# The last output tiles: roots and norm weights of two tiles interleaved, three tiles in other PSUM banks, input loads ahead of output stores

## The chip, the cores and the metric

The kernel runs on the 8 cores of one Trainium2 chip, one program on all of them. The metric is the device time in microseconds (us) of the slowest core. TensorE does the matrix products, VectorE (DVE in the profile), ScalarE (ACT) and GpSimd (POOL) the element-wise work, and SyncE (SP) issues transfers.

## The reference, cut to what matters

One layer of a hybrid backbone: an attention branch and a retention branch on the same input, merged by gates, one output projection, and a layer norm over the residual sum. The change touches only the last lines:

```python
m = (ga * oa.astype(F32) + gr * orr.astype(F32)).astype(x.dtype)
out = (m @ p['w_out']).astype(F32)
y = _layernorm(DEEPNORM_ALPHA * x.astype(F32) + gate * out, LN_EPS)
y = (y * p['ln_g'].astype(F32) + p['ln_b'].astype(F32)).astype(x.dtype)
```

## The kernel before

Each core takes 1536 tokens of its own (512 of context, 1024 latent) and 1024 latent ones of its neighbour for keys and values. The program has four stages: start, attention, retention, and the output stage (`pe_out`, `act_out`, `dve_out`, `pool_out`, `sp_out`), of which this document is about the end. Order on every engine is the order of the code; between engines it is set by semaphores.

The output stage has 24 sets. A set is 128 output columns j for 512 tokens (`tg`): four products into PSUM banks 0 to 5, in turn (L1484), two tanh on ScalarE, two combinations on VectorE, and their sum into `mT` on GpSimd (L1599). The last 8 sets (16 to 23) are those of the third group of tokens, and behind each of them goes one output tile, `tile(tt)`. There are 12 output tiles of 128 tokens by 1024 columns, so tiles 0 to 7 run beside sets 16 to 23, and tiles 8 to 11 after the last set. A tile goes this way:

- TensorE multiplies `mT` with the gated output weights, in two halves of 8 products, into banks 6 and 7 (L1469). Each half first waits until the mix of the tile before has read its bank (`z_add`).
- VectorE's `mix` adds alpha times the input tile `X4` (3 buffers) to each half, into `Z` (4 buffers; L1530), then takes the statistics (L1534) and their aggregate (L1536). It waits for the input's load and for the store that last read this `Z`.
- GpSimd's `root` makes 1/sqrt(var + eps) and the bias, in four tiny operations, one waiting for the other (L1573, L1575 the power, L1577, L1579).
- ScalarE's `norm` applies them (L1500).
- GpSimd's `gain` multiplies by the norm weights `ln_g` (L1583).
- VectorE's `shift` adds `ln_b` (L1540).
- SyncE stores the tile to `y` (L1625).

GpSimd runs root and gain of one tile back to back: in set n those of tile n - 17, and after the sets those of tiles 7 to 11. VectorE runs mix of tile tt and then shift of tile tt - 2. SyncE loads input tile tt + 3 when mix tt has read its buffer (L1623), then waits for shift tt and stores tile tt, all in one queue. ScalarE's norms follow the tanh of their set, and after the sets come alone.

Of the kernel before, what the change touches and what calls it, by code (L numbers as in the profile page):

```python
# [10 lines left out]
ALU = mybir.AluOpType  # L11
# [12 lines left out]
ALPHA = (2.0 * 1) ** 0.25  # L24
# [1404 lines left out]
def wg_turn(n):  # L1429

    return n // 2 if n < 16 else n - 8


def set_end(turn):

    return 2 * turn + 1 if turn < 8 else turn + 8


def wg_buffer(turn):

# [12 lines left out]


def pe_out(nc, d, t, s):
    pe = nc.tensor
    PS = t.PS

    def tile(tt):
        W = t.WOc if tt < 4 else t.WOl  # L1460
        if tt == 0:
            pe.wait_ge(s.wo, 16)
        if tt in (0, 4, 8):
            pe.wait_ge(s.g_m, 24 if tt == 8 else 16)
        for hf in range(2):
            if tt:
                pe.wait_ge(s.z_add, 2 * tt + hf - 1)
            for kt in range(8):
                ins = pe.matmul(PS[:, 6 + hf, :], lhsT=t.mT[:, kt, tt * 128:(tt + 1) * 128],  # L1469
                                rhs=W[:, kt, hf * 512:(hf + 1) * 512], start=(kt == 0), stop=(kt == 7))  # L1470
            ins.then_inc(s.o_pe, 1)

    for n, (j, tg) in enumerate(OUT_SETS):
        turn = wg_turn(n)
        W = t.WG[wg_buffer(turn)]
        pe.wait_ge((s.wg_ld0, s.wg_ld1, s.wg_ld2)[wg_buffer(turn)], 16 * wg_count(turn))
# [12 lines left out]
    for tt in range(8, 12):
        tile(tt)  # L1490
# [25 lines left out]
def dve_out(nc, d, t, s):  # L1516
    dve = nc.vector
    PS = t.PS

    def mix(tt):  # L1520
        u = tt % 4
        dve.wait_ge((s.x4_ld0, s.x4_ld1, s.x4_ld2)[tt % 3], 16 * (tt // 3 + 1))
        if tt >= 4:
            dve.wait_ge((s.y_out0, s.y_out1, s.y_out2, s.y_out3)[u], 16 * (tt // 4))
        else:
            dve.wait_ge(s.wo, 16)
        for hf in range(2):
            cols = slice(hf * 512, (hf + 1) * 512)
            dve.wait_ge(s.o_pe, 2 * tt + hf + 1)
            dve.scalar_tensor_tensor(out=t.Z[u][:, cols], in0=t.X4[tt % 3][:, cols], scalar=ALPHA, in1=PS[:, 6 + hf, :],  # L1530
                                     op0=ALU.mult, op1=ALU.add).then_inc(s.z_add, 1)
        for hf in range(2):
            dve.wait_ge(s.z_add, 2 * tt + hf + 1)
            dve.bn_stats(out=t.st6b[u][:, hf, :], in_=t.Z[u][:, hf * 512:(hf + 1) * 512]).then_inc(s.z_st, 1)  # L1534
        dve.wait_ge(s.z_st, 3 * tt + 2)
        dve.bn_aggr(out=t.mvb[u], in_=t.st6b[u]).then_inc(s.z_st, 1)  # L1536

    def shift(tt):
        dve.wait_ge(s.y_g, tt + 1)
        dve.tensor_tensor(out=t.Z[tt % 4], in0=t.Z[tt % 4], in1=t.lnrow[:, 1, :], op=ALU.add).then_inc(s.y_b, 1)  # L1540

    for n in range(24):
        dve.wait_ge(s.g_a, n + 1)
        dve.wait_ge(s.g_pe, 4 * n + 3)
        dve.scalar_tensor_tensor(out=t.ta[n % 2], in0=t.ta[n % 2], scalar=1.0, in1=PS[:, (4 * n + 2) % NB4, :],  # L1545
                                 op0=ALU.add, op1=ALU.mult).then_inc(s.g_ta, 1)
        dve.wait_ge(s.g_r, n + 1)
        dve.wait_ge(s.g_pe, 4 * n + 4)
        dve.scalar_tensor_tensor(out=t.tr[n % 2], in0=t.tr[n % 2], scalar=1.0, in1=PS[:, (4 * n + 3) % NB4, :],  # L1549
                                 op0=ALU.add, op1=ALU.mult).then_inc(s.g_tr, 1)  # L1550
        if n >= 16:
            mix(n - 16)
            if n >= 18:
                shift(n - 18)
    for tt in range(8, 14):
        if tt < 12:
            mix(tt)
        shift(tt - 2)


def pool_out(nc, d, t, s):
    pool = nc.gpsimd
    ld = (s.wo_ld0, s.wo_ld1, s.wo_ld2, s.wo_ld3)

    def scale_wo(kt):
        pool.wait_ge(ld[kt % 4], 16 * (kt // 4 + 1))
        pool.tensor_tensor(out=t.WOc[:, kt, :], in0=t.Z[kt % 4], in1=t.gate_bc[:, 0, :], op=ALU.mult).then_inc(s.wo, 1)
        pool.tensor_tensor(out=t.WOl[:, kt, :], in0=t.Z[kt % 4], in1=t.gate_bc[:, 1, :], op=ALU.mult).then_inc(s.wo, 1)

    def root(tt):  # L1570
        u = tt % 4
        pool.wait_ge(s.z_st, 3 * tt + 3)
        pool.tensor_tensor(out=t.rsb[u], in0=t.mvb[u][:, 1:2], in1=t.eps2[:, 0:1], op=ALU.add).then_inc(s.z_var, 1)  # L1573
        pool.wait_ge(s.z_var, 3 * tt + 1)
        pool.tensor_tensor(out=t.rsb[u], in0=t.rsb[u], in1=t.mhalf2[:, 0:1], op=ALU.pow).then_inc(s.z_var, 1)  # L1575
        pool.wait_ge(s.z_var, 3 * tt + 2)
        pool.tensor_tensor(out=t.nbb[u], in0=t.mvb[u][:, 0:1], in1=t.rsb[u], op=ALU.mult).then_inc(s.z_var, 1)  # L1577
        pool.wait_ge(s.z_var, 3 * tt + 3)
        pool.tensor_tensor(out=t.nbb[u], in0=t.zero1, in1=t.nbb[u], op=ALU.subtract).then_inc(s.z_nb, 1)  # L1579

    def gain(tt):
        pool.wait_ge(s.y_n, tt + 1)
        pool.tensor_tensor(out=t.Z[tt % 4], in0=t.Z[tt % 4], in1=t.lnrow[:, 0, :], op=ALU.mult).then_inc(s.y_g, 1)  # L1583

    pool.wait_ge(s.ln_ld, 16)
    for n, (j, tg) in enumerate(OUT_SETS):
        for turn in range(2, 16):
            old = turn - 2 if turn < 8 else turn - 3
            if turn != 8 and set_end(old) == n - 1:
                pool.wait_ge(s.g_pe, 4 * n)  # L1590
                load_wg(nc, d, t, s, turn)
        if n < 8:
            scale_wo(n)
        if n == 9:
            pool.wait_ge(s.wo, 16)
            load_wg(nc, d, t, s, 8)
        pool.wait_ge(s.g_ta, n + 1)
        pool.wait_ge(s.g_tr, n + 1)
        pool.tensor_tensor(out=t.mT[:, j, tg * 512:(tg + 1) * 512], in0=t.ta[n % 2], in1=t.tr[n % 2], op=ALU.add).then_inc(s.g_m, 1)  # L1599
        if n >= 17:  # L1600
            root(n - 17)
            gain(n - 17)
    for tt in range(7, 12):
        root(tt)
        gain(tt)


def sp_out(nc, d, t, s):
    sp = nc.sync
    sp.dma_start(out=t.lnrow, in_=d.lnrow).then_inc(s.ln_ld, 16)  # L1610
    wov = d.wout.rearrange("(kt p) c -> p kt c", p=128)
    for kt in range(8):
        if kt >= 4:
            sp.wait_ge(s.wo, 2 * (kt - 3))
        sp.dma_start(out=t.Z[kt % 4], in_=wov[:, kt, :]).then_inc((s.wo_ld0, s.wo_ld1, s.wo_ld2, s.wo_ld3)[kt % 4], 16)
    ld = (s.x4_ld0, s.x4_ld1, s.x4_ld2)
    out = (s.y_out0, s.y_out1, s.y_out2, s.y_out3)
    for tt in range(3):
        sp.dma_start(out=t.X4[tt], in_=d.xs[tt * 128:(tt + 1) * 128, :]).then_inc(ld[tt], 16)
    for tt in range(12):  # L1620
        if tt + 3 < 12:
            sp.wait_ge(s.z_add, 2 * tt + 2)
            sp.dma_start(out=t.X4[tt % 3], in_=d.xs[(tt + 3) * 128:(tt + 4) * 128, :]).then_inc(ld[tt % 3], 16)  # L1623
        sp.wait_ge(s.y_b, tt + 1)
        sp.dma_start(out=d.y[tt * 128:(tt + 1) * 128, :], in_=t.Z[tt % 4]).then_inc(out[tt % 4], 16)  # L1625
    for u in range(4):
        sp.wait_ge(out[u], 48)

# [153 lines left out]
```

## Time and profile before

| | |
|---|---|
| median of 3 runs | 1244.4 us (1244.11 to 1258.07) |
| the profiled execution, its own time | 1243.67 us |
| its span, slowest core (the others from 1231.0) | 1242.6 us |
| busy, share of the span: TensorE | 82% |
| VectorE | 44% |
| ScalarE | 46% |
| GpSimd | 31% |

The span runs from the first to the last instruction of the profiled core, core 2. A timeline row gives the start of an instruction (or of several alike in a row) in us from the span's start, how long it took, engine, line, operation, what it writes and reads with shapes, how many, and in brackets the idle time before it and what ended that. Engines: PE TensorE, PEld its weight loads, DVE VectorE, ACT ScalarE, POOL GpSimd, SP SyncE (SPq its queue of transfers). Buffer numbers are left out of names: `s_Z` is any of the four `Z`, and the tile is known by its place in the order.

### The profile page before, as it was taken

To read this page: it belongs to the slowest core of one execution; us is meant where nothing else is said; L and a number is where in the kernel's file an instruction comes from. 1 tells how busy PE (TensorE), PEld (TensorE's weight loads), DVE (VectorE), ACT (ScalarE), POOL (GpSimd) and SP (SyncE) were. 2 spreads that over 40 slices of the span, in tenths; PEclk is the share of its full clock that TensorE was granted. 3 is DMA by queue.
4 is the path that set the end of the run, shared out by engine and by line. 5 is a ranking of instruction groups with operands and counts; after the bars stand their busy time and mean duration, and the time that the engine had idled before them with its cause. 6 is when DMAs were issued, how large, how long until landed. Compare 5 with 4: busy or idle time off the path is not lost.

```text
span 1242.6 us, 26327 instructions; the slowest of 8 cores (1231.0 to 1242.6 us)
## 1 busy us (share of the span) xinstructions
PE 1021.4 (82%) x9205; PEld 642.9 (52%) x9296; DVE 550.1 (44%) x1480; ACT 571.8 (46%) x838; POOL 387.3 (31%) x552
## 2 busy tenths in 40 slices
PE   1355788899999989999987799889988279999993
PEld 1333545556565646465654676666666134444441
DVE  2244464654536363645442234444455311213674
ACT  1344446575565656565657345445555311121221
POOL 3123341331505051423310102222211258423556
PEclk8577899999999999999989899999999679999997
DMA  9995220201102020200020022212200268656954
GB/s 186 174 204 149 84 36 18 36 18 18 28 11 35 19 35 19 36 19 2 18 39 15 2 31 32 31 27 31 31 6 6 52 160 178 95 79 99 160 156 146
DMA packets 58032, 78.24 MB, mean 63 GB/s; under 512 B 5552, under 2 KB 48304, under 8 KB 57648
## 3 DMA queue, kind: packets, MB, share of 16 engines
q0 software_dynamic: 42640, 38.80, 22.5%
q1 hardware_dynamic: 13392, 37.30, 9.2%
q8 instruction: 79, 1.29, 0.4%
q10 hardware_dynamic: 1872, 0.44, 0.2%
q14 instruction: 49, 0.40, 0.1%
HBM read 103.80 MB, written 11.53 MB: 93 GB/s over the span
## 4 chain that ended last, share of the span: by engine, by line
PE 63%; DVE 9%; issue 9%; DMA 8%; ACT 6%; POOL 4%; DVEq 0%; ACTq 0%; POOLq 0%; SPq 0%
PE PS L1484 13%; PE PS L808 10%; PE PS L749 9%; PE PS L1194 8%; PE PS L787 6%; PE PS L746 5%; DMA s_wm<-w_mod 4%; PE PS L1199 3%; DMA s_WG<-wg 3%; ACT s_E L858 2%; DMA s_XT<-xs 2%; PE PS L1469 2%; DVE s_oa L995 1%; POOL s_Z L1583 1%; PE PS L818 1%
## 5 line engine op out<-in xcount | busy, mean ns | idle before, releaser
L858 ACT ACTIVATE s_E<-PS 128x1024 bf16<-128x1024 f32 x304 | 308.0, 1023 | 187.8 <-PE PS L787 187.5
L808 PE MATMUL PS<-s_vS,s_E 128*128 128x129 bf16 x2176 | 170.1, 221 | 15.4 <-ACT s_E L858 10.5
L808 PEld LDWEIGHTS PS<-s_vS,s_E 128*128 128x128 bf16 x2176 | 141.6, 98 | 66.2 <-issue 32.6
L749 PE MATMUL PS<-s_hTa,s_WA 128*128 128x512 bf16 x528 | 148.2, 388 | 5.1 <-issue 2.8
L1072 POOL TENSOR_TENSOR s_ss<-s_ss,s_eps 128x2 f32<-128x2 f32 x48 | 9.6, 201 | 324.1 <-DVE s_o L999 324.1
L787 PE MATMUL PS<-s_qT,s_kT 64*128 64x256 bf16 x1088 | 107.7, 277 | 0.0
L1484 PE MATMUL PS<-s_hTa,s_WG 128*128 128x512 bf16 x377 | 90.2, 392 | 20.2 <-DMA s_WG<-wg 19.9
L1194 PE MATMUL PS<-s_WR,s_hTa 128*128 128x256 bf16 x768 | 93.8, 278 | 7.9 <-ACT s_qpl L1283 6.7
L1194 PEld LDWEIGHTS PS<-s_WR,s_hTa 128*128 128x128 bf16 x768 | 73.3, 99 | 21.0 <-issue 9.0
L749 PEld LDWEIGHTS PS<-s_hTa,s_WA 128*128 128x128 bf16 x576 | 45.9, 99 | 60.9 <-issue 33.8
L1045 POOL TENSOR_TENSOR s_rs<-s_rs,s_ropeS 128x512 f32<-128x512 f32 x48 | 60.8, 1268 | 52.2 <-DVE s_rs L966 52.2
L746 PE MATMUL PS<-s_WA,s_hTa 128*128 128x128 bf16 x768 | 57.8, 231 | 23.3 <-DVE s_r L967 12.3
L1484 PEld LDWEIGHTS PS<-s_hTa,s_WG 128*128 128x128 bf16 x384 | 38.4, 100 | 68.3 <-issue 26.0
L746 PEld LDWEIGHTS PS<-s_WA,s_hTa 128*128 128x128 bf16 x768 | 48.2, 104 | 35.8 <-issue 35.0
L1506 ACT ACTIVATE s_ta<-PS,s_bgTh 128x512 f32<-128x512 f32 x24 | 16.5, 687 | 106.6 <-PE PS L1484 106.6
L1545 DVE SCALAR_TENSOR_TENSOR s_ta<-s_ta,PS 128x512 f32<-128x512 f32 x24 | 16.5, 688 | 106.9 <-PE PS L1484 106.4
L1599 POOL TENSOR_TENSOR s_mT<-s_ta,s_tr 128x512 bf16<-128x512 f32 x24 | 30.3, 1261 | 89.5 <-DVE s_tr L1549 89.4
L1393 POOL COPY s_qk<-s_qk 128x256 bf16<-128x256 bf16 x24 | 9.5, 397 | 151.8 <-ACT s_qk L1273 151.8
L1332 DVE TENSOR_TENSOR s_kd<-PS,s_kdcol 128x256 bf16<-128x256 f32 x48 | 20.3, 422 | 80.7 <-PE PS L1194 80.7
L1199 PE MATMUL PS<-s_hTa,s_WR 128*128 128x512 bf16 x184 | 43.2, 378 | 14.1 <-ACT s_vr L1276 13.6
L514 PE MATMUL PS<-s_ident,s_XN 128*128 128x128 f32 x160 | 29.2, 347 | 30.6 <-ACT s_XN L476 20.0
L476 ACT ACTIVATE s_XN<-s_XT,s_nbl,s_rsl 128x1024 f32<-128x1024 f32 x20 | 24.8, 1242 | 61.6 <-POOL s_nbl L436 35.5
(181 smaller groups left out, 1814.4 us busy)
## 6 DMA issues: line engine op xcount, KB each, us to landing
s_WG<-wg POOLq DMA_DIRECT2D x16, 1024.0 KB, 10.5
s_XT<-xs SPq DMA_DIRECT2D x20, 512.0 KB, 8.2
s_WA<-wa POOLq DMA_DIRECT2D x8, 1024.0 KB, 10.1
s_wm<-w_mod POOLq DMA_DIRECT2D x6, 1024.0 KB, 27.0
s_WR<-wr POOLq DMA_DIRECT2D x8, 768.0 KB, 8.3
s_X<-xs SPq DMA_DIRECT2D x12, 512.0 KB, 8.0
y<-s_Z SPq DMA_DIRECT2D x12, 512.0 KB, 3.6
s_Z<-w_out SPq DMA_DIRECT2D x8, 512.0 KB, 10.3
```

The lines of the kernel that those rows point to most:

```text
L514: ins = pe.transpose(t.PS[:, pair_bank(p) + kt // 2, c0:c0 + 128], t.XN[g % 3][:, kt * 128:(kt + 1) * 128], t.ident)
L746: ins = pe.matmul(PS[:, b, t4 * 128:(t4 + 1) * 128], lhsT=hcols(t, kt, tt * 128, 128), rhs=W[:, kt, c0:c0 + 128], start=(kt == 0), stop=(k ...
L749: ins = pe.matmul(PS[:, b, :], lhsT=W[:, x, c0:c0 + 128], rhs=hcols(t, x, a * 512, 512), start=(x == 0), stop=(x == 7))
L787: ins = pe.matmul(PS[:, (gs % 2) * 2 + m, j * 256:(j + 1) * 256], lhsT=kap[64 * m:64 * m + 64, :], rhs=t.qT[i][64 * m:64 * m + 64, q0:q0 + ...
L808: ins = pe.matmul(PS[:, 4 + qt, m * 256:m * 256 + 129], lhsT=E[:, m, j, qt * 128:(qt + 1) * 128], rhs=vap, start=(kp == 0 and j == 0 and m ...
L858: act.activation(out=t.E[gs % 3], in_=PS[:, b:b + 2, :].rearrange("p m (j q) -> p m j q", j=2), func=AF.Exp, scale=0.125).then_inc(s.ex, 1)
L1045: pool.tensor_tensor(out=t.rs[ri % 2], in0=t.rs[ri % 2], in1=t.ropeS[:, (a - 1) * 512:a * 512], op=ALU.mult).then_inc(s.rope_m, 1)
L1194: ins = pe.matmul(PS[:, b, t2 * 256:t2 * 256 + 256 - c0], lhsT=hcols(t, kt, tt * 128, 128), rhs=t.WR[i][:, kt, c0:256], start=(kt == 0), s ...
L1199: ins = pe.matmul(PS[:, b, :], lhsT=t.WR[i][:, kt, 256:384], rhs=hcols(t, kt, a * 512, 512), start=(kt == 0), stop=(kt == 7))
L1469: ins = pe.matmul(PS[:, 6 + hf, :], lhsT=t.mT[:, kt, tt * 128:(tt + 1) * 128], rhs=W[:, kt, hf * 512:(hf + 1) * 512], start=(kt == 0), sto ...
L1484: ins = pe.matmul(PS[:, u % NB4, :], lhsT=W[:, kt, q * 128:(q + 1) * 128], rhs=src[:, kt, tg * 512:(tg + 1) * 512], start=(kt == 0), stop= ...
L1599: pool.tensor_tensor(out=t.mT[:, j, tg * 512:(tg + 1) * 512], in0=t.ta[n % 2], in1=t.tr[n % 2], op=ALU.add).then_inc(s.g_m, 1)
```

## The change

On GpSimd the roots of tiles 7 to 11 still follow the sets, but each gain stands one root later: root 7, root 8, gain 7, root 9, gain 8, root 10, gain 9, root 11, gain 10. The gain of tile 11 is done by VectorE, between its shifts of tiles 10 and 11. Tiles 9, 10 and 11 go to PSUM banks 0 and 1, 2 and 3, 4 and 5, and no longer wait for a mix; tile 8 waits for the last set's sum, behind which these banks have been read. On SyncE the store of tile tt - 2 now stands where that of tile tt stood: the load of input tile tt + 3 comes ahead of the stores of tiles tt - 2 and later, where it came behind those up to tile tt - 1. No other stage is touched.

```diff
--- before.py
+++ after.py
@@ -1452,6 +1452,11 @@
     nc.gpsimd.dma_start(out=t.WG[b], in_=v).then_inc((s.wg_ld0, s.wg_ld1, s.wg_ld2)[b], 16)
 
 
+def tile_bank(tt):
+
+    return 2 * (tt - 9) if tt >= 9 else 6
+
+
 def pe_out(nc, d, t, s):
     pe = nc.tensor
     PS = t.PS
@@ -1463,10 +1468,10 @@
         if tt in (0, 4, 8):
             pe.wait_ge(s.g_m, 24 if tt == 8 else 16)
         for hf in range(2):
-            if tt:
+            if 0 < tt < 9:
                 pe.wait_ge(s.z_add, 2 * tt + hf - 1)
             for kt in range(8):
-                ins = pe.matmul(PS[:, 6 + hf, :], lhsT=t.mT[:, kt, tt * 128:(tt + 1) * 128],
+                ins = pe.matmul(PS[:, tile_bank(tt) + hf, :], lhsT=t.mT[:, kt, tt * 128:(tt + 1) * 128],
                                 rhs=W[:, kt, hf * 512:(hf + 1) * 512], start=(kt == 0), stop=(kt == 7))
             ins.then_inc(s.o_pe, 1)
 
@@ -1527,7 +1532,7 @@
         for hf in range(2):
             cols = slice(hf * 512, (hf + 1) * 512)
             dve.wait_ge(s.o_pe, 2 * tt + hf + 1)
-            dve.scalar_tensor_tensor(out=t.Z[u][:, cols], in0=t.X4[tt % 3][:, cols], scalar=ALPHA, in1=PS[:, 6 + hf, :],
+            dve.scalar_tensor_tensor(out=t.Z[u][:, cols], in0=t.X4[tt % 3][:, cols], scalar=ALPHA, in1=PS[:, tile_bank(tt) + hf, :],
                                      op0=ALU.mult, op1=ALU.add).then_inc(s.z_add, 1)
         for hf in range(2):
             dve.wait_ge(s.z_add, 2 * tt + hf + 1)
@@ -1552,10 +1557,13 @@
             mix(n - 16)
             if n >= 18:
                 shift(n - 18)
-    for tt in range(8, 14):
-        if tt < 12:
-            mix(tt)
+    for tt in range(8, 12):
+        mix(tt)
         shift(tt - 2)
+    shift(10)
+    dve.wait_ge(s.y_n, 12)
+    dve.tensor_tensor(out=t.Z[3], in0=t.Z[3], in1=t.lnrow[:, 0, :], op=ALU.mult).then_inc(s.y_g, 1)
+    shift(11)
 
 
 def pool_out(nc, d, t, s):
@@ -1602,7 +1610,8 @@
             gain(n - 17)
     for tt in range(7, 12):
         root(tt)
-        gain(tt)
+        if tt > 7:
+            gain(tt - 1)
 
 
 def sp_out(nc, d, t, s):
@@ -1617,12 +1626,13 @@
     out = (s.y_out0, s.y_out1, s.y_out2, s.y_out3)
     for tt in range(3):
         sp.dma_start(out=t.X4[tt], in_=d.xs[tt * 128:(tt + 1) * 128, :]).then_inc(ld[tt], 16)
-    for tt in range(12):
+    for tt in range(14):
         if tt + 3 < 12:
             sp.wait_ge(s.z_add, 2 * tt + 2)
             sp.dma_start(out=t.X4[tt % 3], in_=d.xs[(tt + 3) * 128:(tt + 4) * 128, :]).then_inc(ld[tt % 3], 16)
-        sp.wait_ge(s.y_b, tt + 1)
-        sp.dma_start(out=d.y[tt * 128:(tt + 1) * 128, :], in_=t.Z[tt % 4]).then_inc(out[tt % 4], 16)
+        if tt >= 2:
+            sp.wait_ge(s.y_b, tt - 1)
+            sp.dma_start(out=d.y[(tt - 2) * 128:(tt - 1) * 128, :], in_=t.Z[(tt - 2) % 4]).then_inc(out[(tt - 2) % 4], 16)
     for u in range(4):
         sp.wait_ge(out[u], 48)
```

## Rows read from the trace of the kernel before

**Rows 1.** Spans and granted clock of the cores
```profile
core 2: 1242.6 us, clock 0.939
...
core 6: 1242.6 us, clock 0.949
```

**Rows 2.** Waits from 1205 us to the end
```profile
ACT s_Z L1500 <- POOL s_nbb L1579: 25.7, 5, 5.5
```

**Rows 3.** Timeline of GpSimd: start, us, instruction, idle time before
```profile
1201.38 0.19 POOL L1573 TENSOR_TENSOR s_rsb<-s_mvb,s_eps 128x1 f32<-128x1 f32 x1
...
1206.71 1.17 POOL L1573 TENSOR_TENSOR s_rsb<-s_mvb,s_eps 128x1 f32<-128x1 f32 x1
...
1209.05 0.19 POOL L1579 TENSOR_TENSOR s_nbb<-s_zero,s_nbb 128x1 f32<-128x1 f32 x1
1210.71 3.14 POOL L1583 TENSOR_TENSOR s_Z<-s_Z,s_lnrow 128x1024 f32<-128x1024 f32 x1 [1.48 <-ACT s_Z L1500]
...
1223.83 2.35 POOL L1583 TENSOR_TENSOR s_Z<-s_Z,s_lnrow 128x1024 f32<-128x1024 f32 x1 [1.48 <-ACT s_Z L1500]
...
1226.47 1.45 POOL L1575 TENSOR_TENSOR s_rsb<-s_rsb,s_mhalf 128x1 f32<-128x1 f32 x1
...
1228.39 0.19 POOL L1579 TENSOR_TENSOR s_nbb<-s_zero,s_nbb 128x1 f32<-128x1 f32 x1
...
1236.27 2.34 POOL L1583 TENSOR_TENSOR s_Z<-s_Z,s_lnrow 128x1024 f32<-128x1024 f32 x1 [1.48 <-ACT s_Z L1500]
```

**Rows 4.** Timeline of VectorE over the same stretch
```profile
1204.89 2.94 DVE L1540 TENSOR_TENSOR s_Z<-s_Z,s_lnrow 128x1024 f32<-128x1024 f32 x1
1207.75 1.27 DVE L1530 SCALAR_TENSOR_TENSOR s_Z<-s_X,PS 128x512 f32<-128x512 f32 x2
...
1210.32 0.21 DVE L1536 BATCH_NORM_AGGREGATE s_mvb<-s_st6b 128x2 f32<-128x12 f32 x1
1210.45 1.20 DVE L1540 TENSOR_TENSOR s_Z<-s_Z,s_lnrow 128x1024 f32<-128x1024 f32 x1
1213.86 1.29 DVE L1530 SCALAR_TENSOR_TENSOR s_Z<-s_X,PS 128x512 f32<-128x512 f32 x2 [2.21 <-DMA s_X<-xs]
...
1226.28 1.23 DVE L1540 TENSOR_TENSOR s_Z<-s_Z,s_lnrow 128x1024 f32<-128x1024 f32 x1 [0.85 <-POOL s_Z L1583]
...
1238.71 1.22 DVE L1540 TENSOR_TENSOR s_Z<-s_Z,s_lnrow 128x1024 f32<-128x1024 f32 x1 [4.99 <-POOL s_Z L1583]
```

**Rows 5.** Timeline of core 6, the other slowest core
```profile
1201.64 0.19 POOL L1573 TENSOR_TENSOR s_rsb<-s_mvb,s_eps 128x1 f32<-128x1 f32 x1
...
1217.33 1.28 DVE L1530 SCALAR_TENSOR_TENSOR s_Z<-s_X,PS 128x512 f32<-128x512 f32 x2
1217.38 2.35 POOL L1583 TENSOR_TENSOR s_Z<-s_Z,s_lnrow 128x1024 f32<-128x1024 f32 x1 [1.75 <-ACT s_Z L1500]
```

**Rows 6.** Timeline of the DMA queue of SyncE
```profile
1207.90 0.34 SPq L1625 DMA_DIRECT2D y<-s_Z  x1
1208.34 0.38 SPq L1623 DMA_DIRECT2D s_X<-xs  x1
```

**Rows 7.** DMA issues, last us to landing; from 1207:1209, then from 1166:1168
```profile
y<-s_Z SPq DMA_DIRECT2D x1, 512.0 KB, 3.8
s_X<-xs SPq DMA_DIRECT2D x1, 512.0 KB, 5.3
...
s_WG<-wg POOLq DMA_DIRECT2D x1, 1024.0 KB, 15.0
y<-s_Z SPq DMA_DIRECT2D x1, 512.0 KB, 8.8
```

**Rows 8.** Timeline of TensorE
```profile
1199.05 7.07 PE L1469 MATMUL PS<-s_WOl,s_mT 128*128 128x512 bf16 x31
1208.57 5.30 PE L1469 MATMUL PS<-s_WOl,s_mT 128*128 128x512 bf16 x16 [2.45 <-DVE s_Z L1530]
```

**Rows 9.** Busy time by window; behind the engines the granted clock (PEclk)
```profile
1210.00:1212.00 2.00, 2.00 (x6) 0.76 (x5) 1.55 (x3) 0.57 (x1) 1.29 (x1) 0.50 0.96 145
```

## The prediction

> **What bounds the kernel now.** I read the views in this order: the spans of all cores, the chain of work that ended last, the waits of the last 40 us, then the timelines of GpSimd, VectorE, TensorE and the DMA queue over that stretch, and last the landing times of single transfers. The time is that of the slowest core; cores 2 and 6 tie at 1242.6 us [rows 1]. The reader is to see first that the end isn't set by TensorE: ScalarE spends 25.7 us in five waits for GpSimd's last root operation [rows 2]. The chain of a tile there is root, norm, gain, all in turn: GpSimd makes the root (L1573 to L1579), ScalarE the norm (L1500) while GpSimd does nothing for 1.48 us, GpSimd the gain (L1583, 2.35 us), and only then the next tile's root starts. From the gain of tile 9 (1223.83) to that of tile 11 (1236.27) are 12.44 us, 6.22 us a tile [rows 3]. VectorE's shift of tile 11 ends the work at 1238.71 + 1.22 = 1239.93 [rows 4]; the span ends 2.67 us behind it, when the last store has landed. The profiled execution's own time is 1243.67 us, 1.07 above that span; the median of the runs is 1244.4, 0.7 above the profiled one.
>
> The second thing to see is a mutual exclusion. Shift (two operands in SBUF) takes 1.20 us, but 2.94 when it starts under a gain, and it then ends at 1207.83 [rows 4]. The other way round, GpSimd's pow took 1.45 us under a shift (1226.47 to 1227.92; the shift ran 1226.28 to 1227.51), its first root operation 1.17 instead of 0.19, and a gain 3.14 instead of 2.35 [rows 3]. Mix (one operand in PSUM) doesn't do this: on core 6 it ran beside a gain that kept its 2.35 us, and each half of the mix its 0.64 [rows 5].
>
> **What stays.** Up to the root of tile 7 no order of GpSimd or VectorE changes. Its first operation ends at 1206.71 + 1.17 = 1207.88, its last at 1209.05 + 0.19 = 1209.24 [rows 3], so the rest of a root after its first operation is 1.36 us. Mix of tile 8 starts at 1207.75, its statistics are whole at 1210.53: 2.78 us from mix to aggregate. Shift of tile 6 is over at 1210.45 + 1.20 = 1211.65 [rows 4].
>
> **GpSimd's new order** is root 7, root 8, gain 7, root 9, gain 8, root 10, gain 9, root 11, gain 10. It removes the 1.48 us of idle time per tile, for the norm now runs under the gain of the tile before. It adds no instruction. It moves root 8 ahead of gain 7, which was free to run at 1210.7: gain 7 and everything behind it now wait for the statistics of tile 8. Worked out:
> Root 8 can start at about 1210.6, under shift 6, so its first operation ends about 0.05 us after that shift (as 1207.88 stands to 1207.83), at 1211.70, and the root at 1211.70 + 1.36 = 1213.06. Gain 7 follows, 1213.05 to 1215.40 (it ended at 1213.85 before, so 1.55 us are lost first).
> From then on each turn is the end of a gain, the next root with one shift in it, and the next gain. Gain 9 ended at 1226.18, root 10 at 1228.39 + 0.19 = 1228.58: 2.40 us, with the shift's hold in it [rows 3]. A gain adds 2.35 and starts some 0.04 early, as back-to-back instructions do here: 2.31. The turn is 4.71 us instead of 6.22. Ends: gain 8 1220.11, gain 9 1224.82, root 11 1227.22, gain 10 1229.53.
>
> **The end.** VectorE then does shift 10 (released 0.10 after the gain, as 1226.28 stands to 1226.18; 1.20 us), gain 11 itself (no row shows a multiply there: 0.64 us, a half tile's mix, bounds it from below and 2.35, GpSimd's row, from above; I take 1.20, shift's own form and operands [rows 4]), a hand-over of 0.1, and shift 11, 1.22. Norm 11 is ready long before, at 1227.22 + 1.48 = 1228.7. Sum: 1229.53 + 0.10 + 1.20 + 1.20 + 0.10 + 1.22 = 1233.35, against 1239.93: 6.6 us. Behind root 11 the end is 6.1 us long instead of 5.1 before (1239.93 less 1234.8), so the interleaving gives 1 us back there. Left on GpSimd, gain 11 would run from 1229.5 to 1231.85 and hold shift 10 behind it, then shift 11: about 1231.85 + 0.05 + 1.2 + 1.2 = 1234.3, so its move to VectorE is worth about 1 us.
>
> **The cover: VectorE, TensorE, stores.** The turn holds only if the statistics come before GpSimd wants them. Mix 9 can start at 1211.65, when shift 6 is over. Before it waited till 1213.86 for its input [rows 4], loaded from 1208.34, behind the store at 1207.90 [rows 6], landing 5.3 us later [rows 7]. The new queue issues that load after mix 6, some 14 us sooner, and the load of tile 11 after mix 8, at 1209.1; at 5.3 us it lands at 1214.4 and is wanted at 1221.4, so no input is late. Every load is issued ahead of the store in its turn, so it costs a store about 0.4 us of queue, but mix and therefore load are done before the shift which that store waits for. Mix 9 also needs the store of tile 5 landed (same buffer): 1207.90 + 3.8 = 1211.7 [rows 6, 7]. So mix 9 starts at 1211.8, its aggregate is whole at 1214.6, wanted at 1215.4: 0.8 us of slack. Shift 7 runs 1215.5 to 1216.7, mix 10 gives its aggregate at 1219.4, wanted at 1220.1 (0.7 slack; store 6, issued 1211.7, has landed by 1215.5). Mix 11 starts at 1221.4, aggregate 1224.2, wanted 1224.8 (0.6 slack; store 7, issued 1216.8, lands by 1220.6).
> TensorE: tiles 7 and 8 end at 1206.12, 3.5 us each; tile 9 waited 2.45 us for mix 8 and then took 5.30 us, at a granted clock that fell to 0.50, the 1.2 GHz level [rows 8, 9]. In banks 0 to 5 tiles 9 to 11 go on at once: done at 1209.7, 1213.2 and 1216.7, each before its mix. Without this edit tile 9 would end at 1213.9 and mix 9's aggregate 2.78 - 0.64 us later, at 1216.0, 0.6 late. At 5.30 us each they would end at 1211.4, 1216.7 and 1222.0; the last then costs 0.6 us, just the slack. So the banks and the loads save nothing by themselves; they are the cover for GpSimd's shorter turn.
>
> In the rows a store with a load issued 0.44 us behind it still landed in 3.8 us [rows 6, 7]. The Trainium skill (DMA: Bandwidth & Descriptors, section Queues, rings and completion order) says that each ring consumes its descriptors in order, which speaks against putting loads ahead of stores: store 6 would follow load 11, which lands at 1209.1 + 5.3 = 1214.4, and be in at 1217.0, 0.35 us after VectorE wants it, inside the slack of 0.7. By that rule store 5, ahead of load 11, isn't held.
>
> **The sum.** Core 2 saves 6.6 us. Core 6 starts this stretch 0.26 us later (1201.64 against 1201.38 [rows 3, 5]) and ended level, so with the same turns it is the slowest: 6.3. On the profiled execution 1243.67 - 6.3 = 1237.4; on the median 1244.4 - 6.3 = 1238.1. I forecast 1238.1.
>
> **Rivals.** (1) The statistics are late, since load 11 holds store 5 (they are issued 1.2 us apart). Store 5 then lands with the load at 1214.4, mix 9's aggregate is whole at 1217.3 instead of by 1215.4, and GpSimd stands 1.9 us: 1240.0. For it speaks the small slack; against it that store 5 before had a load even closer behind it.
> (2) Shift's hold costs GpSimd less. The order matters: the shift starts 0.19 us before the pow. Were the pow first, or the hold absent, the root would cost 1.55 us from the gain's end instead of 2.40; VectorE's own turn (2.78 + 1.20 + 0.1) of 4.1 us would then bound, and root 8 would end 0.85 sooner. Over the first root and three turns that is 0.85 + 3 x 0.6 = 2.7, so 1235.4. The rows of both directions speak against it. The Trainium skill (SBUF — State Buffer, section Who interferes with whom) says that the instruction issued first has the shared read port for its whole length; by it pow-first is the one way to this time, and the trace agrees with the hold (1.45 us).
> (3) Slower than before: stores that land as late as the slowest did, 8.8 us [rows 7]. Mix 9 waits for store 5 till 1216.7, its aggregate is whole at 1219.6, shift 7 ends at 1220.75, store 7 is issued then and lands at 1229.6; mix 11's aggregate comes at 1232.5, root 11 ends (under shift 9) at 1235.1, gain 10 at 1237.4, then 3.8 us: the last shift ends at 1241.3, 1.4 later than before: 1245.8. Each us of landing over about 4.6 costs twice (stores 5 and 7), so it decides from about 8 us. That store ran beside a load of gate weights (1 MB, 15.0 us); the code issues the last of them in set 21 of 0 to 23, ahead of this stretch, where a store took 3.8.
>
> **Chances and range.** Forecast 0.77, rival 1 0.13, rival 2 0.06, rival 3 0.04. The range 1235.4 to 1241.5 takes in the first three, with 1.5 above rival 1 for the unknown gain on VectorE (2.35 instead of 1.20 adds 1.15). 2% is 25 us, about what a measurement of this kernel can tell from no change, and all four cases lie within 7 us: within 2% 0.98, either side 0.01.
>
> **What would show it.** After: gains on GpSimd 4.7 us apart, with no idle time marked as a wait for the norm; a pow of about 1.45 us once per turn; TensorE's four last tiles without a break at full clock, done at about 1217; mix 9 starting at about 1211.8 with no wait for its input; the last three instructions of VectorE about 1.2 us each. Wrong would be: GpSimd waiting for the aggregate (rival 1), gains 4.1 us apart (rival 2), VectorE's mixes waiting for y's landing (rivals 1, 3), or a VectorE gain over 2 us.

## Result and profile after

The changed kernel takes 1237.33 us in the median (5 runs), against 1244.4 before: 7.1 us less. The ratio is 0.9939, with a 95% interval of 0.9922 to 0.9956, which is 5.5 to 9.7 us. One of the five executions, at 1362.89 us, ran in a slower state that this program falls into at times, with a granted clock of about 0.80 on cores 0 to 3, and the ratio leaves such executions out. Measured once more, beside a later experiment, it was 0.9946 (0.9931 to 0.9962). The profiled execution took 1235.69 us.

Spans differ by some us from execution to execution, also ahead of the changed code: the last sum into `mT` starts at 1191.67 us on core 5 of this execution and at 1199.99 on core 5 of the repeated run. So the experiments below are read by the **stretch**: from the start of the last sum into `mT` (the GpSimd row that writes `s_mT`) to the end of VectorE's last shift. Before, it took 38.71, 38.60, 39.78, 39.09, 40.37, 38.45, 39.46 and 38.42 us on cores 0 to 7 (mean 39.1); after, 33.09 to 33.12 on all eight. The two cores that tied for the slowest save 39.78 - 33.10 = 6.7 (core 2) and 39.46 - 33.09 = 6.4 (core 6).

Spans of these two cores after the change, for [rows 1]:

```profile
core 2: 1233.4 us, clock 0.939
...
core 6: 1234.7 us, clock 0.952
```

Timeline of GpSimd on core 6, the slowest, for [rows 3]: the last sum into `mT`, root 8's first operation, gain 7, a pow, and gains 8 to 10. L1599 of before is L1607 here, L1573 is L1581, L1575 is L1583, L1583 is L1591.

```profile
1198.87 1.26 POOL L1607 TENSOR_TENSOR s_mT<-s_ta,s_tr 128x512 bf16<-128x512 f32 x1 [3.76 <-DVE s_tr L1554]
...
1209.39 1.02 POOL L1581 TENSOR_TENSOR s_rsb<-s_mvb,s_eps 128x1 f32<-128x1 f32 x1 [1.44 <-DVE s_mvb L1541]
...
1211.72 2.36 POOL L1591 TENSOR_TENSOR s_Z<-s_Z,s_lnrow 128x1024 f32<-128x1024 f32 x1
...
1214.37 1.44 POOL L1583 TENSOR_TENSOR s_rsb<-s_rsb,s_mhalf 128x1 f32<-128x1 f32 x1
...
1216.43 2.35 POOL L1591 TENSOR_TENSOR s_Z<-s_Z,s_lnrow 128x1024 f32<-128x1024 f32 x1
...
1221.13 2.35 POOL L1591 TENSOR_TENSOR s_Z<-s_Z,s_lnrow 128x1024 f32<-128x1024 f32 x1
...
1225.83 2.34 POOL L1591 TENSOR_TENSOR s_Z<-s_Z,s_lnrow 128x1024 f32<-128x1024 f32 x1
```

The gains from tile 7 on start 4.71, 4.70 and 4.70 us apart instead of 6.22, and none has idle time in brackets. The pow is held under the shift as before, 1.44 us. Root 8 waits 1.44 us for mix 8's aggregate and is then held under shift 6.

Timeline of VectorE on core 6, for [rows 4]: mix 9 and its aggregate, then shift 10, gain 11 (L1565) and shift 11.

```profile
1210.28 1.28 DVE L1535 SCALAR_TENSOR_TENSOR s_Z<-s_X,PS 128x512 f32<-128x512 f32 x2
...
1212.86 0.21 DVE L1541 BATCH_NORM_AGGREGATE s_mvb<-s_st6b 128x2 f32<-128x12 f32 x1
...
1228.28 1.23 DVE L1545 TENSOR_TENSOR s_Z<-s_Z,s_lnrow 128x1024 f32<-128x1024 f32 x1 [3.47 <-POOL s_Z L1591]
1229.42 1.22 DVE L1565 TENSOR_TENSOR s_Z<-s_Z,s_lnrow 128x1024 f32<-128x1024 f32 x1
1230.74 1.22 DVE L1545 TENSOR_TENSOR s_Z<-s_Z,s_lnrow 128x1024 f32<-128x1024 f32 x1
```

Mix 9 starts with no wait, 1210.28 - 1198.87 = 11.41 us into the stretch. Its aggregate is whole at 1213.07; root 9's first operation starts at 1214.04, behind gain 7, so the slack is 0.97 us.

Timeline of TensorE on core 6, for [rows 8]: tiles 7 to 11 in one row without a break, 3.49 us each.

```profile
1197.77 17.43 PE L1474 MATMUL PS<-s_WOl,s_mT 128*128 128x512 bf16 x78
```

DMA issues of core 6 from 1206 to 1207.5 us, with us to landing, for [rows 7]: store 5. Store 6, issued at 1210.43, landed in 3.6, and load 11, issued at 1207.81, in 4.0.

```profile
y<-s_Z SPq DMA_DIRECT2D x1, 512.0 KB, 3.0
```

Waits on core 6 from 1202 us to the end (us in total, times, longest): GpSimd waits once for a norm (gain 6, still in the loop) and once for an aggregate (root 8); no row has VectorE waiting for an input or a store.

```profile
POOL s_Z L1591 <- ACT s_Z L1505: 1.5, 1, 1.5
POOL s_rsb L1581 <- DVE s_mvb L1541: 1.4, 1, 1.4
```

### The profile page after: what moved, and what is told of

Read it like the earlier page. It is cut to its first block, busy times and chain, and to the rows that moved or that the text cites. A ratio compares the mean times of both kernels' runs of the same rounds, so it can differ in the third digit from the quotient of the medians.

```text
span 1234.7 us, 26321 instructions; the slowest of 8 cores (1227.0 to 1234.7 us)
## 1 busy us (share of the span) xinstructions
PE 1020.9 (83%) x9205; PEld 644.4 (52%) x9296; DVE 550.0 (45%) x1481; ACT 571.8 (46%) x838; POOL 384.1 (31%) x551
## 4 chain that ended last, share of the span: by engine, by line
PE 63%; DVE 10%; issue 9%; DMA 9%; ACT 5%; POOL 4%; DVEq 0%; ACTq 0%; POOLq 0%; SPq 0%
PE PS L1489 11%; PE PS L808 11%; PE PS L749 9%; PE PS L1194 8%; PE PS L787 6%; PE PS L746 5%; DMA s_wm<-w_mod 4%; PE PS L1199 3%; DMA s_WG<-wg 3%; PE PS L1474 2%; ACT s_E L858 2%; DMA s_XT<-xs 2%; DVE s_oa L995 1%; PE PS L818 1%; DVE s_st L553 1%
## 5 line engine op out<-in xcount | busy, mean ns | idle before, releaser
L1607 POOL TENSOR_TENSOR s_mT<-s_ta,s_tr 128x512 bf16<-128x512 f32 x24 | 30.2, 1259 | 87.2 <-DVE s_tr L1554 87.1
L1273 ACT ACTIVATE s_qk<-PS 128x256 bf16<-128x256 f32 x48 | 18.2, 380 | 74.2 <-PE PS L1210 46.0
```

## Experiments: one part undone, one part alone

**Interleaving undone.** Banks and loads stay as changed.

```diff
     for tt in range(7, 12):
         root(tt)
-        if tt > 7:
-            gain(tt - 1)
+        gain(tt)
...
     shift(10)
-    dve.wait_ge(s.y_n, 12)
-    dve.tensor_tensor(out=t.Z[3], in0=t.Z[3], in1=t.lnrow[:, 0, :], op=ALU.mult).then_inc(s.y_g, 1)
     shift(11)
```

> The changed kernel with only its first part undone: GpSimd does root and gain of a tile back to back again, gain 11 included; the other banks and the earlier loads stay. Measured by the stretch from the start of the last sum into mT to the end of the last shift, which took 38.4 to 40.4 us on the 8 cores before and 33.1 on each after. Theory (the gain is GpSimd's shorter turn; banks and loads are only its cover): the serial chain of root, norm and gain is back, a tile takes 6.2 us, the stretch 39.9 us give or take 0.6, the ratio to before 0.998 to 1.002. Rival (the inputs and the banks that come early are themselves worth the time): the stretch is 36 us or less and the ratio stays near 0.995.

The stretch is 39.77 to 39.81 us on all eight cores, 39.9 having been expected. The profiled execution took 1242.38 us; there is no ratio to before. Timelines of core 5, gains 9 and 11 and the last shift:

```profile
1228.74 2.34 POOL L1589 TENSOR_TENSOR s_Z<-s_Z,s_lnrow 128x1024 f32<-128x1024 f32 x1 [1.48 <-ACT s_Z L1505]
...
1234.96 2.34 POOL L1589 TENSOR_TENSOR s_Z<-s_Z,s_lnrow 128x1024 f32<-128x1024 f32 x1 [1.48 <-ACT s_Z L1505]
1237.40 1.23 DVE L1545 TENSOR_TENSOR s_Z<-s_Z,s_lnrow 128x1024 f32<-128x1024 f32 x1 [5.00 <-POOL s_Z L1589]
```

The 1.48 us of waiting for each norm are back, and the gains stand 6.22 us apart. Banks and loads alone change the stretch of a core by -0.6 to +1.4 us and end its spread; they don't shorten it, and in the mean it is 0.7 longer than before. On core 5 of the kernel before, the gains from tile 8 on started 5.48, 6.13 and 6.22 us apart, with one pow held to 1.45 us; here they start 6.22 apart each time, and three are held to 1.44 or 1.45. The rival (36 us or less) falls.

**Interleaving alone.** Here, and in the next two runs, the parts undone are taken back to the lines of the kernel before.

```diff
 def tile_bank(tt):
-    return 2 * (tt - 9) if tt >= 9 else 6
+    return 6
...
-            if 0 < tt < 9:
+            if tt:
...
-    for tt in range(14):
+    for tt in range(12):
         if tt + 3 < 12:
...
-        if tt >= 2:
-            sp.wait_ge(s.y_b, tt - 1)
-            sp.dma_start(out=d.y[(tt - 2) * 128:(tt - 1) * 128, :], in_=t.Z[(tt - 2) % 4]).then_inc(out[(tt - 2) % 4], 16)
+        sp.wait_ge(s.y_b, tt + 1)
+        sp.dma_start(out=d.y[tt * 128:(tt + 1) * 128, :], in_=t.Z[tt % 4]).then_inc(out[tt % 4], 16)
```

> Only the first part of the change: roots and gains interleaved and gain 11 on VectorE, with all tiles in banks 6 and 7 and the loads queued behind the stores as before. Theory: the cover is gone in two places. Mix 9 waits for its input till about 13.7 us into the stretch instead of 11.6, so GpSimd waits some 1.3 us for its statistics, and mix 11 is late by 0 to 0.8 us; the stretch is 34.4 to 35.3 us instead of 33.1. Rival (the cover is worth nothing): 33.1. Rival (without it the interleaving is worth nothing, since gain 7 then waits behind a late root): 38 us or more.

The stretch is 33.5 to 35.1 us (mean 34.4) over the cores: three cores lie in the expected range (34.4 to 35.3), five below it, by up to 0.9. The ratio to before is 0.9933 (0.9889 to 0.9977), not to be told from the whole change by time. The timeline of core 3, with 35.01 us, shows both places (VectorE's mixes, GpSimd's first root operations):

```profile
1201.41 0.69 DVE L1535 SCALAR_TENSOR_TENSOR s_Z<-s_X,PS 128x512 f32<-128x512 f32 x1 [0.85 <-DMA s_X<-xs]
...
1202.89 0.69 DVE L1535 SCALAR_TENSOR_TENSOR s_Z<-s_X,PS 128x512 f32<-128x512 f32 x1 [0.80 <-PE PS L1474]
...
1205.23 1.02 POOL L1581 TENSOR_TENSOR s_rsb<-s_mvb,s_eps 128x1 f32<-128x1 f32 x1 [0.96 <-DVE s_mvb L1541]
...
1212.68 1.29 DVE L1535 SCALAR_TENSOR_TENSOR s_Z<-s_X,PS 128x512 f32<-128x512 f32 x2 [1.43 <-DMA s_X<-xs]
...
1215.62 1.02 POOL L1581 TENSOR_TENSOR s_rsb<-s_mvb,s_eps 128x1 f32<-128x1 f32 x1 [0.99 <-DVE s_mvb L1541]
```

Mix 9's first half waits 0.85 us for its input and its second half 0.80 for TensorE; root 9 waits 0.96 for the aggregate. Mix 11 waits 1.43 for its input, root 11 then 0.99.

**Old banks, and old loads.** The two parts of the diff above, one at a time.

> The changed kernel with all tiles in banks 6 and 7 again, each half waiting for the mix before it. Theory: tile 9 starts only behind mix 8 and is done between 12.0 us (full clock) and 13.8 us (half clock) after the start of the last sum into mT; mix 9's statistics come up to 0.6 us late; stretch 33.1 to 33.9 us. Rival (TensorE bounds once GpSimd's turn is short): each tile waits for the mix before and the stretch grows by over 2 us.

Six cores have 33.10 to 33.13 us, cores 1 and 6 have 33.99 and 34.05, 0.1 above what was expected. Timeline of core 6, TensorE, VectorE and GpSimd:

```profile
1205.71 8.75 PE L1474 MATMUL PS<-s_WOl,s_mT 128*128 128x512 bf16 x32 [2.46 <-DVE s_Z L1535]
...
1211.12 0.69 DVE L1535 SCALAR_TENSOR_TENSOR s_Z<-s_X,PS 128x512 f32<-128x512 f32 x1 [1.50 <-PE PS L1474]
...
1213.46 1.02 POOL L1581 TENSOR_TENSOR s_rsb<-s_mvb,s_eps 128x1 f32<-128x1 f32 x1 [0.96 <-DVE s_mvb L1541]
```

Tiles 9 and 10 take 8.75 us here, where 7.0 is the time at full clock; mix 9's second half waits for it and root 9 for the aggregate, 0.96 us. The granted clock is 0.78 from 1204 to 1208 us and 0.80 from 1208 to 1212, and on core 1 it is 0.69 from 1200 to 1204; on the other six cores it is 1.00 at this place, though TensorE stood idle for the same 2.4 to 2.5 us ahead of tile 9. So TensorE bounds this one turn on the two cores with the lower clock, and nothing on the other six. The rival (over 2 us) falls.

> The changed kernel with the loads queued behind the stores as before; banks and interleaving stay. Theory: mix 9 waits for its input as it did, till about 13.7 us into the stretch, GpSimd waits some 1.3 us for its statistics, and the input of tile 11 may cost 0 to 0.8 us more: stretch 34.3 to 35.2 us. Rival (input loads hidden anyway): 33.1 us.

The stretch is 33.2 to 34.2 us (mean 33.6): a miss, the range began at 34.3. The direction was right, and so was mix 9 as the first place, but on the eight cores mix 9 waited 0.8 to 1.2 us, and 2.21, the wait of core 2 before [rows 4], had been carried over; core 6 before had 0.96. The second place was another than expected. Timeline of core 7, the worst, mixes 9, 10 and 11 among its rows:

```profile
1206.53 1.28 DVE L1535 SCALAR_TENSOR_TENSOR s_Z<-s_X,PS 128x512 f32<-128x512 f32 x2 [1.14 <-DMA s_X<-xs]
...
1209.47 1.03 POOL L1581 TENSOR_TENSOR s_rsb<-s_mvb,s_eps 128x1 f32<-128x1 f32 x1 [0.35 <-DVE s_mvb L1541]
...
1212.01 1.29 DVE L1535 SCALAR_TENSOR_TENSOR s_Z<-s_X,PS 128x512 f32<-128x512 f32 x2 [1.56 <-DMA s_X<-xs]
...
1214.95 1.02 POOL L1581 TENSOR_TENSOR s_rsb<-s_mvb,s_eps 128x1 f32<-128x1 f32 x1 [0.79 <-DVE s_mvb L1541]
1215.84 1.28 DVE L1535 SCALAR_TENSOR_TENSOR s_Z<-s_X,PS 128x512 f32<-128x512 f32 x2
```

Mixes 9 and 10 wait 1.14 and 1.56 us for inputs, and GpSimd 0.35 and 0.79 for the aggregates behind them; mix 11 doesn't wait. On all cores mix 10 waits, 0.4 to 1.6 us, and mix 11 on two only, 0.3: in the old queue the load of tile 10 stands behind store 6, which the expectation had left out. In the mean the old loads cost 0.5 us, the old banks 0.2, and both together 1.3 (0.4 to 2.0 on a core), out of the 6 that the interleaving brings.

**Gain 11 on GpSimd.**

```diff
     for tt in range(7, 12):
         root(tt)
         if tt > 7:
             gain(tt - 1)
+    gain(11)
...
     shift(10)
-    dve.wait_ge(s.y_n, 12)
-    dve.tensor_tensor(out=t.Z[3], in0=t.Z[3], in1=t.lnrow[:, 0, :], op=ALU.mult).then_inc(s.y_g, 1)
     shift(11)
```

> The changed kernel with gain 11 back on GpSimd, behind gain 10. The stretch from the last sum into mT to the end of the last shift was 33.1 us with the change. Theory (both engines hold each other's two-operand instructions): gain 11 starts when gain 10 ends, shift 10 waits under it, and shift 11 comes last; the stretch grows by 0.9 to 1.0, to 34.0 us. Rival (GpSimd's gain and VectorE's shift run beside each other): GpSimd's 2.31 us and the last shift, 33.0 us or less.

The stretch is 33.81 to 33.84 us, 0.72 more than with the change; doing gain 11 on VectorE is worth that, not the 0.9 to 1.0 reckoned. The two last shifts end 2.22 us behind gain 11, where the prediction had 2.45. The direction and the hold are as expected: gains 10 and 11 follow on each other, and shift 10 waits under gain 11 (timeline of core 7; each row is two instructions).

```profile
1225.69 4.63 POOL L1589 TENSOR_TENSOR s_Z<-s_Z,s_lnrow 128x1024 f32<-128x1024 f32 x2
...
1228.13 4.41 DVE L1545 TENSOR_TENSOR s_Z<-s_Z,s_lnrow 128x1024 f32<-128x1024 f32 x2 [3.47 <-POOL s_Z L1589]
```

**Gain 7 first.** The prediction charged 1.55 us for gain 7 standing behind root 8. Here it stands ahead of it.

```diff
-    for tt in range(7, 12):
+    root(7)
+    gain(7)
+    root(8)
+    for tt in range(9, 12):
         root(tt)
-        if tt > 7:
-            gain(tt - 1)
+        gain(tt - 1)
```

> The changed kernel with gain 7 ahead of root 8 again, and the interleaving only from root 9 on. Theory (the 1.5 us that gain 7 loses behind root 8 are not on the path, since root 9 waits for mix 9's statistics anyway): gain 7 ends early, root 8 runs partly under shift 7 and ends some 2 us later than with the change, root 9 follows it, and gain 8 ends 0.4 us sooner: stretch 32.7 us, between 32.3 and 33.1. Rival (the 1.5 us are lost on the path): 31.6 us.

The stretch is 32.98 to 33.01 us, 0.1 less than with the change: inside the expected range, so this order doesn't win the 1.55 us back. In the timeline of GpSimd on core 3 gain 7 now runs under shift 6 (3.16 us), root 8's pow starts 0.11 us ahead of shift 7 (1210.89 to 1212.09 on VectorE) and keeps its 0.55, root 8's third operation is held under that shift (0.67), and gain 8 even waits 0.25 us for norm 8:

```profile
1207.33 3.16 POOL L1591 TENSOR_TENSOR s_Z<-s_Z,s_lnrow 128x1024 f32<-128x1024 f32 x1 [1.48 <-ACT s_Z L1505]
...
1210.78 0.55 POOL L1583 TENSOR_TENSOR s_rsb<-s_rsb,s_mhalf 128x1 f32<-128x1 f32 x1
...
1211.47 0.67 POOL L1585 TENSOR_TENSOR s_nbb<-s_mvb,s_rsb 128x1 f32<-128x1 f32 x1
...
1214.22 2.35 POOL L1591 TENSOR_TENSOR s_Z<-s_Z,s_lnrow 128x1024 f32<-128x1024 f32 x1 [0.25 <-ACT s_Z L1505]
```

Gain 7 ends 1.5 us sooner than with the change, and then roots 8 and 9 stand in a row between it and gain 8. Root 9 doesn't wait for its statistics, as the expectation had it: they are whole at 1210.97, and it starts at 1212.42.

## Experiments: the hold, and late stores

**ln_b in PSUM.** The claim that a shift holds GpSimd since both its operands are in SBUF can be tried by moving one.

```diff
 # act_out, behind norm(7)
+            act.wait_ge(s.z_add, 18)
+            act.activation(out=PS[:, 6:8, :], in_=t.lnrow[:, 1, :].rearrange("p (a b) -> p a b", a=2), func=AF.Identity).then_inc(s.lnp, 1)
 # dve_out, shift(tt) for tt >= 7
+        if tt == 7:
+            dve.wait_ge(s.lnp, 1)
+        dve.tensor_tensor(out=t.Z[tt % 4].rearrange("p (a b) -> p a b", a=2), in0=t.Z[tt % 4].rearrange("p (a b) -> p a b", a=2),
+                          in1=PS[:, 6:8, :], op=ALU.add).then_inc(s.y_b, 1)
```

> The changed kernel with the shift's second operand moved: ScalarE copies ln_b into banks 6 and 7 once mix 8 has read them, and shifts 7 to 11 read it there, so that they have one operand in SBUF as mix has. Theory (a shift holds GpSimd only since both its operands are in SBUF): pow takes 0.55 us in every root, GpSimd's turn is 3.9 us, and VectorE's own turn of 4.1 us bounds instead; three turns shorter by 0.6 and a little at the end, the stretch is 30.9 us, between 30.5 and 31.5. Rival (any VectorE instruction of that length holds GpSimd, or the operand in PSUM makes the shift longer): 33.1 us or more.

The stretch is 30.89 to 30.94 us on every core, as expected (30.9). Timeline of core 4, ScalarE's copy (L1522), shift 7, the pow of root 9, root 10's first operation, gains 9 and 10:

```profile
1209.19 1.01 ACT L1522 ACTIVATE PS<-s_lnrow 128x1024 f32<-128x1024 f32 x1
...
1214.26 1.22 DVE L1554 TENSOR_TENSOR s_Z<-s_Z,PS 128x1024 f32<-128x1024 f32 x1 [1.19 <-POOL s_Z L1601]
1214.38 0.55 POOL L1593 TENSOR_TENSOR s_rsb<-s_rsb,s_mhalf 128x1 f32<-128x1 f32 x1
...
1218.33 0.19 POOL L1591 TENSOR_TENSOR s_rsb<-s_mvb,s_eps 128x1 f32<-128x1 f32 x1 [0.42 <-DVE s_mvb L1545]
...
1219.82 2.35 POOL L1601 TENSOR_TENSOR s_Z<-s_Z,s_lnrow 128x1024 f32<-128x1024 f32 x1
...
1223.64 2.34 POOL L1601 TENSOR_TENSOR s_Z<-s_Z,s_lnrow 128x1024 f32<-128x1024 f32 x1
```

The shift (L1554) keeps its 1.22 us, and the pow that starts under it takes 0.55 instead of 1.44. GpSimd now waits for VectorE's aggregate (0.42 us), so VectorE bounds that turn: the gains from tile 7 on start 3.82, 4.28 and 3.82 us apart. The rival falls. The Trainium skill (SBUF — State Buffer, section Who interferes with whom) says that a VectorE instruction with at most one SBUF input, outside the modes that take two ports, doesn't contend with GpSimd; the pow of 0.55 us agrees.

**Both rows in PSUM: a version ahead of both kernels.** `ln_g` goes to banks 0 and 1 in the same way behind norm 8, and gain 10 moves to VectorE too.

```diff
 # pool_out
-        if tt > 7:
+        if 7 < tt < 11:
             gain(tt - 1)
 # dve_out, in place of shift 10, gain 11, shift 11
+    for tt in (10, 11):
+        if tt == 10:
+            dve.wait_ge(s.lnp, 2)
+        dve.wait_ge(s.y_n, tt + 1)
+        zt = t.Z[tt % 4].rearrange("p (a b) -> p a b", a=2)
+        dve.tensor_tensor(out=zt, in0=zt, in1=PS[:, 0:2, :], op=ALU.mult).then_inc(s.y_g, 1)
+        shift(tt)
```

> The edit before, and beside it ln_g copied by ScalarE into banks 0 and 1 once mix 9 has read them; gain 10 moves to VectorE too, so the end is gain 10, shift 10, gain 11, shift 11 there, with one operand each in PSUM, while GpSimd ends with root 11. Theory: VectorE starts gain 10 behind shift 9 instead of waiting for root 11 and gain 10 on GpSimd; the stretch is 29.4 us, between 29.0 and 30.3, 3.7 less than with the change. Rival (root 11, or norm 11 behind it, is late and bounds): 30.5 us or more.

The stretch is 29.53 to 29.59 us; the time is 1232.07 us in the median, the ratio to before 0.9912 (0.9895 to 0.9928). The changed kernel, run beside it:

> The changed kernel itself once more, beside the edit before it on the same chip. Every theory: the stretch is 33.1 us on every core, and the time lies 3.7 us above that of the kernel with both rows in PSUM, if what sets the start of the stretch is the same in both.

It has a stretch of 33.10 to 33.13 us and 1237.28 us in the median. The version is 3.6 us shorter by the stretch, as expected, and 5.2 by the medians; the 1.6 between them lie outside the stretch, and their cause is open. In the timeline of core 6 its last five instructions on VectorE follow each other, from shift 9 on:

```profile
1223.25 1.22 DVE L1557 TENSOR_TENSOR s_Z<-s_Z,PS 128x1024 f32<-128x1024 f32 x1 [0.28 <-POOL s_Z L1607]
1224.39 1.22 DVE L1581 TENSOR_TENSOR s_Z<-s_Z,PS 128x1024 f32<-128x1024 f32 x1
1225.71 1.22 DVE L1557 TENSOR_TENSOR s_Z<-s_Z,PS 128x1024 f32<-128x1024 f32 x1
1226.84 1.21 DVE L1581 TENSOR_TENSOR s_Z<-s_Z,PS 128x1024 f32<-128x1024 f32 x1
1228.16 1.22 DVE L1557 TENSOR_TENSOR s_Z<-s_Z,PS 128x1024 f32<-128x1024 f32 x1
```

The order with gain 7 first, in this version:

```diff
-    for tt in range(7, 12):
+    root(7)
+    gain(7)
+    root(8)
+    for tt in range(9, 12):
         root(tt)
-        if 7 < tt < 11:
+        if tt < 11:
             gain(tt - 1)
```

> That order in the kernel with both rows of the norm weights in PSUM, whose stretch was 29.55 us. Theory: there GpSimd waits for VectorE, shift 7 and mix 10 come sooner, but root 8, root 9 and gain 8 are in a row ahead of shift 8: 0.3 us less, between 28.8 and 29.5. Rival (VectorE's chain bounds alone, and starts 1.2 us sooner): 28.3 us or less.

The stretch is 29.09 to 29.13 us, 0.4 less, in the expected range; its single execution took 1233.07 us, so no gain in time is shown.

**Late stores.** The third rival is tried by loads that nobody needs, ahead of stores 5, 6 and 7: one each (`range(1)`), then two as here.

```diff
         if tt >= 2:
             sp.wait_ge(s.y_b, tt - 1)
+            if 5 <= tt - 2 <= 7:
+                for k in range(2):
+                    sp.dma_start(out=t.DUM[2 * (tt - 7) + k], in_=d.xs[(2 * tt + k) * 128:(2 * tt + k + 1) * 128, :]).then_inc(s.dum, 16)
```

> The changed kernel with one more load of 512 KB, into a buffer that nobody reads, queued right ahead of each of the stores of tiles 5, 6 and 7. It tries the rival of the prediction in which those stores land late and mixes 9 to 11 wait for them. With the change store 5 landed in about 3 us and GpSimd had 0.97 us of slack at root 9, so it may land in 4.6. Theory: the store is issued 0.4 us later and lands in about 5 us; half a us is lost at mix 9 and little or nothing at mix 11: stretch 33.1 to 34.4 us instead of 33.1, nearer 33.7. Rival (a store has far more slack): 33.1 us.

With one load each the stretch is 34.7 to 35.5 us (mean 35.1): a miss, the range ended at 34.4. In the timeline of VectorE on core 7 mixes 9, 10 and 11 wait for a store:

```profile
1211.39 1.28 DVE L1538 SCALAR_TENSOR_TENSOR s_Z<-s_X,PS 128x512 f32<-128x512 f32 x2 [2.17 <-DMA y<-s_Z]
...
1216.79 1.28 DVE L1538 SCALAR_TENSOR_TENSOR s_Z<-s_X,PS 128x512 f32<-128x512 f32 x2 [1.49 <-DMA y<-s_Z]
...
1220.99 1.28 DVE L1538 SCALAR_TENSOR_TENSOR s_Z<-s_X,PS 128x512 f32<-128x512 f32 x2 [0.29 <-DMA y<-s_Z]
```

> The same with two such loads ahead of each of the three stores. Theory (each us of landing beyond about 4.6 costs twice, at mixes 9 and 11): the stores are issued 0.9 us later and land in about 7 us; 3.3 us lost at mix 9 and 2.7 at mix 11, stretch 39.1 us, between 37 and 41, about the time of the kernel before. Rival (it costs once, since mix 11's wait falls into the time won at mix 9): 35.5 to 36.5 us.

With two loads each it is 38.8 to 41.2 us (mean 39.7), where 39.1 was expected, about the time of the kernel before. Timeline of VectorE on core 6 (mixes 9, 10 and 11), and then the DMA issues of stores 5, 6 and 7 there, from 1206 to 1207, 1210 to 1211 and 1218 to 1219 us, last the us to landing:

```profile
1213.69 1.28 DVE L1538 SCALAR_TENSOR_TENSOR s_Z<-s_X,PS 128x512 f32<-128x512 f32 x2 [4.11 <-DMA y<-s_Z]
...
1220.17 1.28 DVE L1538 SCALAR_TENSOR_TENSOR s_Z<-s_X,PS 128x512 f32<-128x512 f32 x2 [2.57 <-DMA y<-s_Z]
...
1227.06 1.28 DVE L1538 SCALAR_TENSOR_TENSOR s_Z<-s_X,PS 128x512 f32<-128x512 f32 x2 [2.97 <-DMA y<-s_Z]
```

```profile
y<-s_Z SPq DMA_DIRECT2D x1, 512.0 KB, 6.8
...
y<-s_Z SPq DMA_DIRECT2D x1, 512.0 KB, 9.4
...
y<-s_Z SPq DMA_DIRECT2D x1, 512.0 KB, 8.4
```

Three mixes wait, but two of the waits make the path. Mix 11 starts when store 7 has landed (issued at 1218.52, 8.4 us). Store 7 waits for shift 7, which stands on VectorE behind mix 9, and mix 9 waited for store 5. The wait of mix 10, for store 6, lies beside this path. This is the prediction's path, and its price, each us of landing over 4.6 twice, can be tried. The edit also issues store 5 later in the stretch, by 0.4 us with one load and by 0.9 with two, and this counts like landing. Over the eight cores stores 5 and 7 landed in 5.4 and 5.3 us with one load and in 7.3 and 7.3 with two (means): by the price 2.3 and 7.1 us, measured 2.0 and 6.6. The whole gain can be lost to stores alone, at about 8 us of landing.

## Why the prediction was right, and where a term was off

Predicted were 1238.1 us and 6.3 less; measured 1237.33 and 7.1 less, with the interval from 5.5 to 9.7. By its steps, in us from the start of the last sum into `mT` (1200.15 in the profile before, 1198.87 on core 6 after):

- **Root 8 and gain 7.** Predicted end of gain 7: 1215.40, so 15.25. Measured: 1211.72 + 2.36 - 1198.87 = 15.21.
- **GpSimd's turn.** Predicted 4.71, measured 4.70 to 4.71. Gain 10's end: 29.38 against 29.30.
- **The end on VectorE.** Predicted 1.20, 1.20 and 1.22 with a hand-over of 0.1; measured 1.23, 1.22 and 1.22. Last shift: 33.20 against 33.09.
- **The cover.** Mix 9 at 11.65, measured 11.41, since store 5 landed in 3.0 us and not in 3.8; slack at root 9 0.8, measured 0.97. TensorE done at 16.55, measured 16.33.
- **The sum.** Core 2 was to save 6.6 and saved 6.7; core 6 was to save 6.3 and saved 6.4. The two profiled executions differ by 1243.67 - 1235.69 = 8.0 us: 6.4 of core 6's stretch, and 1200.42 - 1198.87 = 1.55 ahead of it. Of the changed lines only SyncE's queue runs there, and it isn't the cause: on core 6 the sums of sets 16 to 23 take 72.51 us from start to start before and after, and the first set's sum already starts at 1014.27 instead of 1016.69. In the repeated run the slowest core began at 1199.99. So the 0.8 between forecast and median is of the size of that spread; its cause is left open.

What was off, term by term. That the banks and loads save nothing by themselves held (39.8 us without the interleaving, 0.7 more than the mean before), but their worth as cover was mis-sized: mix 9's input was priced at 2.2 us of wait from core 2's row [rows 4], and without the early loads the cores waited 0.8 to 1.2 there, a second time at mix 10, and lost 0.1 to 1.1 in all. Banks were to cost 0.6 at half clock; they cost 0.9 on the two cores whose granted clock fell and nothing on six. Moving gain 11 was to be worth about 1 us; it is 0.72. The 1.55 us "lost first" at gain 7 were rightly in the sum, yet the old order there would have saved only 0.1 of them, for roots 8 and 9 then stand behind gain 7.

The rivals. The first (load 11 holds store 5) didn't come: store 5 landed in 3.0 us, at 1209.6, ahead of load 11 at 1211.8. Store 6 was to land 0.35 us after VectorE wants it if it had to follow load 11; it did land behind that load, at 1214.0, but the load had taken 4.0 us and not 5.3, and VectorE wanted the store at 1215.4. The second rival needed pow free of the hold; the trace has 1.44 us. Both of its ways were seen in other runs: a pow of 0.55 us that started 0.11 ahead of a shift (gain 7 first), and the operand in PSUM, with a stretch of 30.9 us. The 2.7 priced for that case hold 0.85 for root 8, whose hold under shift 6 stayed in that run; the other 1.8 compare with 2.2, since VectorE bounded one of the three turns (4.28 us) and GpSimd the others (3.82). The third didn't come either; its price held when the stores were made late, 2.3 and 7.1 us against 2.0 and 6.6, and so did the point of about 8 us.

## What to carry to other kernels

When one engine waits for another inside every tile of a tail, put the next tile's short chain ahead of this tile's long operation, and price the result by the new turn of that engine, holds included. Then list what must arrive one turn earlier (inputs, output banks, stores that free a buffer), for that is where the gain goes when it goes. If a constant operand makes VectorE hold GpSimd and PSUM banks are free, keep it in PSUM.

## What was not expected of the hardware

Moving a shift's second operand to PSUM cost VectorE nothing: 1.22 us with both operands in SBUF and 1.22 with one in PSUM, and ScalarE copies the 128x1024 row in 1.01 us. A 512 KB store, 2.6 to 3.8 us in the last stretch of the changed kernel, took 5.0 to 7.0 us with one load of its size issued right ahead and 6.3 to 10.1 with two (stores 5, 6 and 7 on the eight cores). And the stretch, spread over 2 us from core to core before, is the same to 0.03 us on all eight cores once no input, bank or clock is on its path. Last, the same 2.4 to 2.5 us of idle TensorE, with the old banks, were followed by a lower granted clock on two cores (0.69 and 0.78 over 4 us) and by 1.00 on six; why is open.
